# A hybrid decoder step on one core: stages that end before their last stores land, weights loaded a stage earlier, and attention outputs kept turned

## The chip, the core and the metric

The kernel runs as one program on 1 core of one Trainium2 chip. The core has five engines, each with its own in-order queue: TensorE (PE, with its weight loads PEld), VectorE (DVE), ScalarE (ACT), GpSimd (POOL) and SyncE (SP, which here only issues DMA). They meet through semaphores. The core's 16 DMA engines serve the queues of SP, ACT and POOL. The metric is the device time of one execution in microseconds (us); a trace of one profiled execution goes with it.

## What is computed

One step of a two-layer decoder: 1024 prompt rows and 64 sample rows (8 sequences of 8 tokens), 1024 wide, so nine tiles of 128 rows, the ninth half full. Layer 0 mixes by retention, layer 1 by forgetting attention over a shared, paged K/V cache of 4096 past tokens per sample sequence; both also attend over 256 memory rows. Each layer ends with a gated ConvFFN. Cut to its frame, the reference is:

```python
for layer in range(DEPTH):                                   # DEPTH = 2
    a = rmsnorm(h, p['g_mix_pre'][layer])
    if layer < N_A:
        o, S = retention_mixer(a, w_in, w_out, mem_k[layer], mem_v[layer], ret_state[layer], pos)
    else:
        k_sh, v_sh, logf_sh = shared_kv(h, p['g_kv'], p['w_kv_shared'], p['b_f'])
        ...
        o = fox_mixer(a, w_in, w_out, keys, vals, Fq, F, pos, k_pos, mem_k[layer], mem_v[layer])
    h = h + rmsnorm(o, p['g_mix_post'][layer])
    f, buf = conv_ffn(rmsnorm(h, p['g_ffn_pre'][layer]), ...)
    h = h + rmsnorm(f, p['g_ffn_post'][layer])

def fox_mixer(...):       # the same softmax(...) @ v for the memory heads; both side by side, times w_out
    s = q . k / sqrt(64) + F_t - F_s ;  p = softmax(s) ;  o = p @ v
    return jnp.concatenate([o, m], axis=-1) @ w_out
```

All outputs (rows, new K/V, log forget gates, memory K/V, retention and convolution states) are returned in float32. Wide products are made of three products of a high and a low part (`w_hi`·`a_lo`, `w_hi`·`a_hi`, `w_lo`·`a_hi`).

## The kernel before

**Stages.** The program is a row of eleven blocks on all engines, and each block ends with a barrier of all of them. With their stretches in the trace (us): `begin` 0 to 282, `attend_a` to 455, `mix_out` to 594, `ffn_up` to 1077, `ffn_down` to 1369, `project` (shared K/V) to 1541, `queries` to 1694, `attend_b` to 2322, `mix_out` to 2465, `ffn_up` to 2947, `ffn_down` to 3240. Where only one of the two of a kind is meant, `mix_out` 0 belongs to layer 0 and `mix_out` 1 to layer 1, and so for the others.

**How a stage ends and begins.** A stage's last stores go out from SP, POOL or ACT. That engine then waits until they have landed (`stored[s].wait_all` L616 in `project` and L866 in `begin`; L1979 for `y_stored` and L2232 for `state_stored` in `ffn_up`), and only then comes to the barrier. The next block's SP issues first loads, and somewhere among them clears the previous stage's semaphores (`clear_old`, L202 to L204, a row of short instructions).

**ffn_up to ffn_down.** `ffn_up` writes its result as `y_hi` and `y_lo` to DRAM, in 22 groups of 128 columns; `ffn_down` reads them back by tiles of 128 rows. Tile 0 comes in four chunks of the inner dimension (`Y0`, L2305 to L2308), each followed by a load of raw `w_down` into `w_raw`; the weights are split into `w_hi` on ACT and `w_lo` on DVE before PE can use them, and raw slots come free only then.

**project and queries.** `project` loads three row tiles, then the raw weights (two halves of 1 MB into its own `raw`), then the other rows. `queries` loads raw weights, gains, and small tables, and clears old semaphores after these.

**attend_b.** The order of all engines' work is one list, made by merging two lists of units by a fixed ratio of costs (`order`, `merged(..., 8 / 9)`). One list is prompt attention: 64 tiles (a pair of heads by 128 queries): scores, softmax, turned probabilities `p_t`, the product with V (`v`, L3281), and unit `u` (L3287), which turns the output back. The product leaves the output turned in PSUM (head features by queries). DVE copies it to `o_t`, PE transposes it, DVE divides it by the row sums and POOL stores it to `cat`, rows by columns. The last two tiles are the samples' memory heads. The other list is paged attention of the samples: 8 batches of 32 pages, in groups of 4, with K pages in a ring `kr` of 12 slots and V pages in a ring `vr`. SP loads the next page when PE has used the slot (L3048, L3099). The samples' memory K and V come in two halves of four batches through one buffer `fb`: the second half is loaded after the first has been used (L3065, L3069).

**mix_out.** Per tile: load `c` (rows of `cat`), transpose it on PE (`turn_c`, L1129, eight transposes), split it into `c_hi` (ACT) and `c_lo` (DVE), 48 products (L1142 to L1144; 32 for the sample tile), normalise, add the residual, normalise again and transpose the result for `ffn_up` (L1152). The raw output weights come in four parts of 1 MB through two slots of `w_raw`; argument `loaded` says how many are there already. `mix_out` 0 has `loaded` 2 (`attend_a` loads them), `mix_out` 1 has 0, because `w_raw` is given back after `ffn_down` 0 and made again after `attend_b`.

## Time and profile before

| | us |
|---|---|
| median of 3 runs | 3247.2 |
| the three runs | 3245.04, 3247.2, 3250.28 |
| the profiled execution | 3245.23 |
| its span, first to last instruction | 3243.6 |
| TensorE busy in it | 2938.2 (91%) |
| VectorE, ScalarE, GpSimd busy | 1673.1, 1151.7, 628.2 |
| mean granted TensorE clock | 0.949 |

Times in the rows are us from the start of the span. In a timeline each line is an instruction, or a run of alike ones (xN): start, time to the end of the last, engine, line, operation, output<-inputs; in brackets the idle time before it and what ended it. A queue's name with q (SPq) is the issue of DMAs, not their transfer. In the windows each engine has its busy time, then come the granted TensorE clock (1.00 is 2.4 GHz, 0.50 is 1.2 GHz), the mean busy share of the DMA engines, and GB/s.

### The profile page before, as it was taken

The page shows a single profiled execution, that of the slowest core. Times are in us where ns is not written, and L with a number is a line of the kernel's source. Part 1 is how long each engine was busy: PE and PEld are TensorE (multiplying, and loading weights), DVE is VectorE, ACT ScalarE, POOL GpSimd, SP SyncE. Part 2 cuts the span into 40 slices and gives each one's busy share as a digit, 9 for nine tenths or more (in the row PEclk, how much of TensorE's full clock was granted, in tenths as well). Part 3 has the DMA queues.
Part 4 walks back from the last instruction along what each step waited for, and adds up shares of the span by engine and source line. Part 5 has one row for each costly group of instructions (what it writes and reads, how often), then busy time and mean ns, then how long its engine had stood idle before and what let it go on. Part 6 is the DMA issues. An engine that isn't in the chain of part 4 may idle for free. (4 is left out here: it accounts for less than half of the span.)

```text
span 3243.6 us, 55573 instructions
## 1 busy us (share of the span) xinstructions
PE 2938.2 (91%) x20353; PEld 2435.8 (75%) x20353; DVE 1673.1 (52%) x3103; ACT 1151.7 (36%) x2266; POOL 628.2 (19%) x807
## 2 busy tenths in 40 slices
PE   8998879799999699899897988997697999996999
PEld 7886667799999588778783544544387999996887
DVE  5112654899999403220424454443147999995022
ACT  5222453444444302131223444443234444443020
POOL 0110210244444000001000111112202444441000
PEclk9998779899999899989998999998798999998999
DMA  5225353133332658641329999999731333236475
GB/s 220 101 78 160 113 175 117 71 108 107 107 107 88 236 198 301 234 169 52 90 56 356 367 379 339 354 339 368 289 114 74 108 107 99 95 100 244 187 291 196
DMA packets 289877, 591.49 MB, mean 182 GB/s; under 512 B 40769, under 2 KB 167618, under 8 KB 272658
## 3 DMA queue, kind: packets, MB, share of 16 engines
q1 hardware_dynamic: 266490, 533.02, 46.3%
q0 software_dynamic: 15200, 31.49, 2.8%
q10 hardware_dynamic: 7992, 24.41, 1.9%
q8 instruction: 119, 1.95, 0.2%
q14 instruction: 76, 0.62, 0.1%
HBM read 482.11 MB, written 106.71 MB: 182 GB/s over the span
## 5 line engine op out<-in xcount | busy, mean ns | idle before, releaser
L2464 PE MATMUL ps<-ffn_down_w_hi,ffn_down_y_lo 128*128 128x512 f32 x704 | 278.5, 396 | 52.2 <-DMA ffn_down_y_lo<-y_lo 28.6
L2465 PE MATMUL ps<-ffn_down_w_hi,ffn_down_y_hi 128*128 128x512 f32 x792 | 311.0, 393 | 0.0
L2466 PE MATMUL ps<-ffn_down_w_lo,ffn_down_y_hi 128*128 128x512 f32 x792 | 310.8, 392 | 0.0
L2166 PE MATMUL ps<-ffn_up_t_hi,ffn_up_w_hi 128*128 128x272 f32 x1408 | 294.1, 291 | 0.0
L2166 PE MATMUL ps<-ffn_up_t_hi,ffn_up_w_lo 128*128 128x272 f32 x1408 | 292.4, 289 | 0.0
L2103 DVE SCALAR_TENSOR_TENSOR ffn_up_cp<-ffn_up_up,ffn_up_tp,ffn_up_cp 128x1024 f32<-128x1024 f32 x176 | 225.5, 1281 | 11.5 <-DVE ffn_up_cp L2103 11.0
L2166 PE MATMUL ps<-b_lo,ffn_up_w_hi 128*128 128x272 f32 x1056 | 220.9, 291 | 8.5 <-DVE ffn_up_w_lo L2058 8.5
L2201 POOL TENSOR_TENSOR ffn_up_w_lo_whole<-w_raw 128x512 f32<-128x512 f32 x88 | 146.4, 1664 | 419.2 <-POOLq L945 280.3
L2166 PEld LDWEIGHTS ps<-ffn_up_t_hi,ffn_up_w_hi 128*128 128x128 f32 x1408 | 224.7, 191 | 0.0
L2166 PEld LDWEIGHTS ps<-ffn_up_t_hi,ffn_up_w_lo 128*128 128x128 f32 x1408 | 223.3, 191 | 0.0
L2166 PE MATMUL ps<-b_hi,ffn_up_w_hi 128*128 128x272 f32 x1056 | 219.8, 290 | 0.0
L2166 PE MATMUL ps<-b_hi,ffn_up_w_lo 128*128 128x272 f32 x1056 | 218.8, 289 | 0.0
L2006 ACT ACTIVATE ffn_up_cp<-ffn_up_up,ffn_up_tp 128x1024 f32<-128x1024 f32 x88 | 109.5, 1245 | 290.3 <-DVE ffn_up_us L2091 280.0
L2464 PEld LDWEIGHTS ps<-ffn_down_w_hi,ffn_down_y_lo 128*128 128x128 f32 x704 | 134.0, 190 | 84.9 <-DMA ffn_down_y_lo<-y_lo 49.8
L2058 DVE TENSOR_TENSOR ffn_up_w_lo<-w_raw,ffn_up_w_hi 128x512 fp32r<-128x512 f32 x176 | 190.5, 1083 | 1.4 <-ACT ffn_up_w_hi L1983 1.4
L2166 PEld LDWEIGHTS ps<-b_lo,ffn_up_w_hi 128*128 128x128 f32 x1056 | 167.2, 190 | 9.3 <-DVE ffn_up_w_lo L2058 9.3
L2466 PEld LDWEIGHTS ps<-ffn_down_w_lo,ffn_down_y_hi 128*128 128x128 f32 x792 | 150.4, 190 | 31.5
L2465 PEld LDWEIGHTS ps<-ffn_down_w_hi,ffn_down_y_hi 128*128 128x128 f32 x792 | 150.6, 190 | 31.1
L2166 PEld LDWEIGHTS ps<-b_hi,ffn_up_w_hi 128*128 128x128 f32 x1056 | 167.9, 191 | 0.0
L2166 PEld LDWEIGHTS ps<-b_hi,ffn_up_w_lo 128*128 128x128 f32 x1056 | 166.8, 190 | 0.0
L2166 PE MATMUL ps<-b_raw,ffn_up_w_hi 128*128 128x272 f32 x704 | 148.2, 292 | 10.2 <-DVE b_raw L2062 6.2
L2166 PE MATMUL ps<-ffn_up_t_lo,ffn_up_w_hi 128*128 128x272 f32 x704 | 147.2, 291 | 5.9 <-issue 4.9
(396 smaller groups left out, 6427.9 us busy)
## 6 DMA issues: line engine op xcount, KB each, us to landing
attend_b_kr<-in_cache_kt SPq DMA_DIRECT2D x256, 384.0 KB, 5.6
attend_b_vr<-in_cache_v SPq DMA_DIRECT2D x256, 384.0 KB, 6.1
w_raw<-in_w_up SPq DMA_DIRECT2D x44, 1024.0 KB, 5.1
ffn_down_y_hi<-y_hi SPq DMA_DIRECT2D x30, 1408.0 KB, 6.1
ffn_down_y_lo<-y_lo SPq DMA_DIRECT2D x30, 1408.0 KB, 10.4
y_hi<-ffn_up_y_hi SPq DMA_DIRECT2D x44, 576.0 KB, 4.5
y_lo<-ffn_up_y_lo SPq DMA_DIRECT2D x44, 512.0 KB, 5.0
w_raw<-in_w_down SPq DMA_DIRECT2D x44, 512.0 KB, 6.4
```

The costliest lines, as they stand in the source:

```text
L2006: last = nc.scalar.activation(out, src(0), ACT.Identity, scale=tap(f, x, 0), bias=tap(f, x, 3))
L2058: V.tensor_tensor(w_lo[:, w], whole(u, w), f32(w_hi[:, w]), ALU.subtract).then_inc(w_lo_done[w], 1)
L2103: last = V.scalar_tensor_tensor(out=out, in0=src(j), scalar=tap(f, x, j), in1=out, op0=ALU.mult, op1=ALU.add)
L2166: last = nc.tensor.matmul(acc[x][:, j, 0:TC], s, m[:, k, j * TC:j * TC + TC], start=(k == 0 and n == 0), stop=(k == KH - 1 and n == 2))
L2201: G.tensor_tensor(out, m, n, op).then_inc(summed[x], 1)
L2464: nc.tensor.matmul(o, yl, w_hi[:, k], start=(k == 0), stop=False)
L2465: nc.tensor.matmul(o, yh, w_hi[:, k], start=(t == PT and k == 0), stop=False)
L2466: last = nc.tensor.matmul(o, yh, w_lo[:, k], start=False, stop=(k == KF - 1))
```

## The change

1. **Four stages end with stores in flight.** `begin`, `project` and both `ffn_up` hand over their last stores' semaphores (`leave`) instead of waiting; the next stage's SP waits for them (`settle`). In `ffn_down` that is ahead of tile 0's fourth chunk, in `attend_a` and `queries` at `clear_old`, which comes after the first loads and in `queries` moves ahead of the small tables.
2. **Raw weights.** `w_raw` lives to the end of the program. The first `w_kv` weights (2 MB) are loaded at the end of `ffn_down` 0 and not in `project`; the first half of `w_out_b` (two loads, 2 MB) at the end of `attend_b`, so `mix_out` 1 begins with `loaded` 2. `queries`' raw weights and `attend_b`'s `fb` lie in `w_raw`.
3. **attend_b.** The output stays turned. Unit `u` no longer transposes `o_t`; two products of 64 columns each spread the reciprocal sums over the partitions (L3381 of the new code), DVE multiplies `o_t` by them, and POOL stores the turned tile to a new scratch `cat_t`. The reciprocal moves ahead of the copy to `o_t`. The sample memory K/V loads have places of their own for both halves and are issued at prompt tiles 48, 51, 54 and 57. The last batch's V pages 8 to 19 go into key slots that are free by then.
4. **mix_out 1** reads eight of nine tiles from `cat_t` and splits them straight from the loaded tile; only the sample tile is transposed.
5. **ffn_down** sets `eps` on DVE after its first weight split; ACT no longer waits for it first.

The diff, cut to its core:

```diff
...
+    def leave(self, sem, total):
+        if isinstance(sem, Counter):
+            sem.added = total
+            sem, total = sem.sem, sem.base + total
+        self.leaving.append((sem, total))
+    def settle(self, eng):
+        for sem, total in self.late:
+            eng.wait_ge(sem, total)
     def clear_old(self, eng):
+        self.settle(eng)
         for s in self.old_sems:
             eng.sem_clear(s)
@@ -460,10 +482,11 @@
                 made.load(sp, t)
...
-                for half in range(2):
+                for half in range(0 if ready and first(n) else 2):
                     need(sp, lo_done, (n - 1) * KD + half * 4 + 4)
                     sp.dma_start(raw[:, half], at(w, n)[:, half * 4:half * 4 + 4, :]).then_inc(loaded[half], 16)
                 if made and first(n):
+                    g.settle(sp)
...
             for s in range(S):
-                stored[s].wait_all(pool, n_chunks * US * 16 * stores)
+                g.leave(stored[s], n_chunks * US * 16 * stores)
     g.close()
...
+    def is_turned(i):
+        return cat_t is not None and tiles[i] != PT
...
+    def columns_in(i, j):
+        if is_turned(i):
+            return c[:, i % 2].rearrange("p (k r) -> p k r", r=P)[:, j * HK:j * HK + HK]
+        return turned(j)
...
-                sp.dma_start(c[:, i % 2], cat[tiles[i]]).then_inc(c_in[i % 2], 16)
+                if i >= 2 and is_turned(i - 2):
+                    sp.wait_ge(c_lo_done, 2 * (i - 1))
+                elif i >= 2:
+                    sp.wait_ge(c_turned, turns(i - 1))
+                rows_in = cat_t[tiles[i]].rearrange("p k r -> p (k r)") if is_turned(i) else cat[tiles[i]]
+                sp.dma_start(c[:, i % 2], rows_in).then_inc(c_in[i % 2], 16)
...
             def turn_c(i):
+                if is_turned(i):
+                    return
                 pe.wait_ge(c_in[i % 2], 16 * (i // 2) + 16)
...
-            sp.wait_ge(y_stored, 32 * KF)
+            g.leave(y_stored, 32 * KF)
...
+                if k1 == KF:
+                    g.settle(sp)
                 for src, dst in zip(y_in, (y_hi, y_lo)):
...
+                if i == TILES + 2 and w_next is not None:
+                    sp.wait_ge(w_lo_done, 2 * KF)
+                    for half in range(2):
+                        sp.dma_start(first_weights(w_raw)[:, half], w_next[:, half * 4:half * 4 + 4, :]).then_inc(next_in, 16)
+            if w_next is not None:
+                sp.wait_ge(next_in, 32)
...
+            g.clear_old(sp)
             sp.dma_start(bias[:], b_f).then_inc(bias_in, 16)
             sp.dma_start(ids[:], pages.broadcast_to([P, R])).then_inc(ids_in, 16)
             sp.dma_start(page_ids[:], pages).then_inc(page_ids_in, 16)
             for dst, src in ((phys, t_in["phys"]), (later_pages, t_in["later_pages"]), (batch_sel, t_in["batch_sel"])):
                 sp.dma_start(dst[:], src).then_inc(tables_in, 16)
             sp.dma_start(lp[:], cache_f).then_inc(pages_in, 16)
-            g.clear_old(sp)
             for u in order:
                 if u[0] == "w" and u[1] >= RS:
                     load_w(u[1])
...
+    def in_keys(b, j):
...
+    def value_page(b, j):
+        if in_keys(b, j):
+            slot, y = key_home(j)
+            return kr[:, slot * GP + y].rearrange("p c k -> p (c k)")
+        return vr[:, v_fill(b, j)[0]]
...
             def load_mk(j):
-                sp.dma_start(mk_s, cache_mem_kt[j * MB:j * MB + MB].rearrange("b p c m -> p b c m")).then_inc(
-                    mk_s_in, 16)
+                for i in range(MB):
+                    sp.dma_start(mem_of(0, j, i), cache_mem_kt[j * MB + i]).then_inc(mk_s_in[j], 16)
             def load_mv(j):
-                sp.dma_start(mv_s, cache_mem_v[j * MB:j * MB + MB].rearrange("b (m p) c -> p b m c", p=P)).then_inc(
-                    mv_s_in, 16)
+                for i in range(MB):
+                    sp.dma_start(mem_of(1, j, i), cache_mem_v[j * MB + i].rearrange("(m p) c -> p m c", p=P)).then_inc(
+                        mv_s_in[j], 16)
+            MEM_AT = {N_FOX + 3 * x: step for x, step in enumerate(((load_mk, 0), (load_mv, 0), (load_mk, 1), (load_mv, 1)))}
             for x in range(KS // GP):
...
+                    else:
+                        for y in range(GP):
+                            load_v(DB - 1, VS + (i - DB * NG) * GP + y)
                     i = b * NG + x - 1 + 2 * FS
                     if x % 2 == 1 and i < DB * NG:
...
-                elif u[0] == "s" and mem_s(u[1]) and u[1] + 1 < len(tiles):
-                    sp.wait_ge(scores_in, u[1] + 1)
-                    load_mk(u[1] + 1 - N_T)
+                    if n + 1 in MEM_AT:
+                        load, j = MEM_AT[n + 1]
+                        load(j)
+            sp.wait_ge(o_in, N_T + 1)
+            for j in range(2):
+                sp.dma_start(out_weights(w_raw)[:, j], w_next[0][:, j * (KD // 2):(j + 1) * (KD // 2), :]).then_inc(next_in, 16)
             g.clear_old(sp)
             sp.wait_ge(bo_done, DB)
             for h in range(LAST):
                 store_sample(sp, DB - 1, h).then_inc(last_stored, 16)
             sp.wait_ge(last_stored, 16 * LAST)
+            sp.wait_ge(next_in, 32)
         @block.gpsimd
         def _(pool):
...
-                    pool.dma_start(cat[b * P:b * P + P, c * P:c * P + P], o[:, n % 2]).then_inc(o_stored[n % 2].sem, 16)
+                    pool.dma_start(cat_t[b][:, c], o[:, n % 2]).then_inc(o_stored[n % 2].sem, 16)
...
-            def turn_out(n):
+            def spread_sums(n):
+                pe.wait_ge(rsum_done, n + 1)
                 pe.wait_ge(ot_ready, n + 1)
-                nc.tensor.transpose(g.ps[:, OUT, P:2 * P], o_t[:], g.ident[:]).then_inc(o_turned, 1)
+                for s in range(2):
+                    last = nc.tensor.matmul(g.ps[half_of(s), OUT, P:2 * P], rsum[:, s:s + 1].broadcast_to([P, DH]), g.ident[:],
+                                            start=True, stop=True)
+                last.then_inc(sums_spread, 1)
...
-            def keep(n):
-                dve.wait_ge(o_in, n + 1)
-                need(dve, o_turned, n)
-                V.tensor_copy(o_t[:], g.ps[:, OUT, 0:P]).then_inc(ot_ready, 1)
-            def divide(n):
+            def sums_out(n):
                 dve.wait_ge(exp_done, heads_before[n + 1])
-                need(dve, o_done, n)
+                need(dve, sums_spread, min(n, N_T))
                 h = heads_of(n)
                 V.reciprocal(rsum[:, 0:h], sums[:, n % 2, 0:h]).then_inc(rsum_done, 1)
-                dve.wait_ge(rsum_done, n + 1)
...
                     V.tensor_scalar(o_ms[:], g.ps[:, OUT, 0:N_MEM], rsum[:, 0:1], None, ALU.mult).then_inc(o_done, 1)
                     return
-                dve.wait_ge(o_turned, n + 1)
+                dve.wait_ge(ot_ready, n + 1)
+                dve.wait_ge(sums_spread, n + 1)
                 need(dve, o_stored[n % 2], 16 * (n // 2))
-                V.tensor_tensor(o[:, n % 2].rearrange("p (s d) -> p s d", s=2),
-                                g.ps[:, OUT, P:2 * P].rearrange("p (s d) -> p s d", s=2), bc(rsum[:], 2, DH),
-                                ALU.mult).then_inc(o_done, 1)
+                V.tensor_tensor(o[:, n % 2], g.ps[:, OUT, P:2 * P], o_t[:], ALU.mult).then_inc(o_done, 1)
...
```

What moves in the order of the engines, in three places. TensorE in `attend_b`, around the outputs of two prompt tiles (names are output<-inputs, then the shape; `attend_b_p` are probabilities being transposed); before:

```order
4543 L3255 MATMUL ps<-ident,attend_b_p 128x128
4544 L3287 MATMUL ps<-ident,attend_b_o_t 128x128
4545 L3255 MATMUL ps<-ident,attend_b_p 128x128
4546 L3211 MATMUL ps<-ident,attend_b_krow 128x128 x4
4547 L3245 MATMUL ps<-attend_b_k_t,q_t 128x512 x2
```

and after:

```order
4543 L3347 MATMUL ps<-ident,attend_b_p 128x128
4544 L3381 MATMUL ps<-ident,attend_b_rsum 64x128 x2
4545 L3347 MATMUL ps<-ident,attend_b_p 128x128
4546 L3303 MATMUL ps<-ident,attend_b_krow 128x128 x4
4547 L3337 MATMUL ps<-attend_b_k_t,q_t 128x512 x2
```

The transposition of `o_t` is replaced in its place by two products of 64 columns; of the 64 such places 54 stand between transpositions of 128 columns, as here. SP from the end of `attend_b` into `mix_out` 1 (ISA rows are page addresses or cleared semaphores); before:

```order
1823 L3059 DMA attend_b_vr<-in_cache_v 128x768
1824 L204 ISA x51
1825 L3035 DMA cat<-attend_b_om 8x64 x6
1826 L3038 UNCONDITIONAL_BRANCH
1827 L946 UNCONDITIONAL_BRANCH
1828 L950 DMA w_raw<-in_w_out_b 128x2048 x2
1829 L954 DMA mix_out_c<-cat 128x1024
```

and after:

```order
1824 L3142 DMA attend_b_vr<-in_cache_v 128x768
1825 L3222 DMA w_raw<-in_w_out_b 128x2048 x2
1826 L219 ISA x51
1827 L3118 DMA cat<-attend_b_om 8x64 x6
1828 L3121 UNCONDITIONAL_BRANCH
1829 L986 UNCONDITIONAL_BRANCH
1830 L998 DMA mix_out_c<-cat_t 128x1024
```

The two weight loads stand behind the last page and ahead of the sample stores. TensorE in `mix_out` 1 between two tiles; before:

```order
5292 L1144 MATMUL ps<-mix_out_w_lo,mix_out_c_hi 128x512
5293 L1129 MATMUL ps<-ident,mix_out_c 128x128 x8
5294 L1152 MATMUL ps<-ident,mix_out_y 128x128 x8
5295 L1142 MATMUL ps<-mix_out_w_hi,mix_out_c_lo 128x512
5296 L1143 MATMUL ps<-mix_out_w_hi,mix_out_c_hi 128x512
```

and after:

```order
5295 L1189 MATMUL ps<-mix_out_w_hi,mix_out_c_hi 128x512
5296 L1190 MATMUL ps<-mix_out_w_lo,mix_out_c_hi 128x512
5297 L1198 MATMUL ps<-ident,mix_out_y 128x128 x8
5298 L1188 MATMUL ps<-mix_out_w_hi,mix_out_c_lo 128x512
5299 L1189 MATMUL ps<-mix_out_w_hi,mix_out_c_hi 128x512
```

The eight transpositions of `c` are gone; those of the normalised row stay.

## Rows read from the trace of the kernel before

**Rows 1.** The page, busy time of each engine, its share and instructions.
```profile
PE 2938.2 (91%) x20353; PEld 2435.8 (75%) x20353; DVE 1673.1 (52%) x3103; ACT 1151.7 (36%) x2266; POOL 628.2 (19%) x807
```

**Rows 2.** Waits of PE, whole span: total us, how many, longest.
```profile
PE ps L2464 <- DVE ffn_down_w_lo L2400: 23.6, 6, 18.7
...
PE ps L3267 <- DMA attend_b_fb<-in_cache_mem_v: 11.8, 1, 11.8
```

**Rows 3.** Windows of `attend_b`: its steady part, its tail, the longest wait.
```profile
1745.00:2215.00 470.00, 424.14 (x4697) 231.41 (x4695) 228.15 (x779) 201.91 (x490) 65.49 (x126) 0.98 0.97 357
2215.00:2322.00 107.00, 75.26 (x932) 37.48 (x932) 19.16 (x68) 28.80 (x78) 26.87 (x53) 0.87 0.90 327
2265.00:2280.00 15.00, 4.64 (x51) 2.82 (x52) 0.48 (x1) 0.00 (x0) 6.19 (x13) 0.54 0.66 239
```

**Rows 4.** Waits of PE between 1745 and 2215, for pages of V.
```profile
PE ps L3333 <- DMA attend_b_vr<-in_cache_v: 2.2, 3, 1.7
```

**Rows 5.** Timeline from `begin` to `attend_a`: last store, first load.
```profile
282.81 0.54 POOL L864 DMA_DIRECT2D z_a<-begin_z  x1 [4.49 <-ACT begin_z L735]
...
285.58 0.33 SPq L1317 DMA_DIRECT2D attend_a_zq<-z_a  x1
```

**Rows 6.** Timeline from `project` to `queries`: last store, first load.
```profile
1543.42 0.54 POOL L609 DMA_DIRECT2D out_kv<-project_z  x1 [4.38 <-ACT project_z L501]
1546.47 0.34 SPq L2549 DMA_DIRECT2D queries_wf<-in_w_f  x1
```

**Rows 7.** Timeline from `ffn_up` 0 to `ffn_down` 0: last store, first load.
```profile
1087.18 0.37 SPq L1961 DMA_DIRECT2D y_lo<-ffn_up_y_lo  x1
1091.89 0.35 SPq L2307 DMA_DIRECT2D ffn_down_y_hi<-y_hi  x1
```

**Rows 8.** Windows from `ffn_up` 0 to `ffn_down` 0: PE, PEld, DVE, ACT, POOL, clock, DMA.
```profile
1087.00:1091.00 4.00, 0.00 (x0) 0.00 (x0) 0.16 (x1) 0.00 (x0) 0.00 (x0) 0.50 0.91 277
1091.00:1093.00 2.00, 0.00 (x0) 0.00 (x0) 0.35 (x2) 0.95 (x2) 0.00 (x0) 0.50 0.05 8
1093.00:1128.00 35.00, 26.28 (x90) 19.64 (x91) 13.61 (x22) 12.70 (x24) 0.00 (x0) 0.82 1.00 392
```

**Rows 9.** Timeline of ACT at the start of `project`.
```profile
1388.69 5.05 ACT L481 ACTIVATE project_w_hi<-project_raw,project_wg 128x512 fp32r<-128x512 f32 x8 [2.54 <-DMA project_raw<-in_w_kv]
```

**Rows 10.** Timeline of PE at three places of `attend_b`.
```profile
1919.39 0.55 PE L3255 MATMUL ps<-ident,attend_b_p 128*128 128x128 f32 x3
1919.87 1.34 PE L3333 MATMUL ps<-attend_b_vr,attend_b_pt 128*32 128x192 f32 x28
...
2014.35 1.31 PE L3281 MATMUL ps<-attend_b_p_t,attend_b_vrow 128*64 128x128 f32 x20
2015.59 0.66 PE L3255 MATMUL ps<-ident,attend_b_p 128*128 128x128 f32 x4
...
2157.97 0.27 PE L3287 MATMUL ps<-ident,attend_b_o_t 128*128 128x128 f32 x1
```

**Rows 11.** Timeline of PE in `mix_out` 1: transpositions of tiles 2 and 3.
```profile
2353.43 1.03 PE L1129 MATMUL ps<-ident,mix_out_c 128*128 128x128 f32 x8
2354.22 0.47 PE L1142 MATMUL ps<-mix_out_w_hi,mix_out_c_lo 128*128 128x512 f32 x1
...
2367.77 1.60 PE L1129 MATMUL ps<-ident,mix_out_c 128*128 128x128 f32 x8 [2.40 <-DMA mix_out_c<-cat]
```

**Rows 12.** Timeline of `mix_out` 0: first load, first product.
```profile
460.51 0.33 SPq L954 DMA_DIRECT2D mix_out_c<-cat  x1
...
468.60 0.78 PE L1142 MATMUL ps<-mix_out_w_hi,mix_out_c_lo 128*128 128x512 f32 x1
```

**Rows 13.** Timeline of `mix_out` 1: first load, first product.
```profile
2327.18 0.85 SPq L950 DMA_DIRECT2D w_raw<-in_w_out_b  x2
...
2340.81 0.78 PE L1142 MATMUL ps<-mix_out_w_hi,mix_out_c_lo 128*128 128x512 f32 x1
```

**Rows 14.** Groups of PEld between 1745 and 2215: count, busy us, mean ns.
```profile
L3281 PEld LDWEIGHTS ps<-attend_b_p_t,attend_b_vrow 128*64 128x64 f32 x912 | 49.3, 138 | 27.7 <-issue 25.5 <-ACT attend_b_pt L3434 1.7 <-DVE attend_b_gm L3544 0.3
```

More of the change, by code:

```diff
@@ L419, in columns_of_gain, with first_weights, project @@
     return gain.rearrange("o (k p) -> p (o k)", p=P)
-def project(g, a, w, n_chunks, tiles, outs, silu=(), rows=None, gain=None):
+def first_weights(w_raw):
+    return w_raw.rearrange("p (h k c) -> p h k c", h=2, k=KD // 2)
+def project(g, a, w, n_chunks, tiles, outs, silu=(), rows=None, gain=None, w_raw=None):
     nc = g.nc
@@ L431, in project @@
     US = tiles // S
-    raw = g.sb("raw", [P, 2, 4, NC])
+    raw = first_weights(w_raw) if w_raw is not None else g.sb("raw", [P, 2, 4, NC])
+    ready = 0 if w_raw is None else 1
     w_hi, w_lo = g.sb("w_hi", [P, KD, NC], F32R), g.sb("w_lo", [P, KD, NC], F32R)
@@ L477, in split @@
                     if k % 4 == 0:
-                        act.wait_ge(loaded[k // 4], 16 * n + 16)
+                        need(act, loaded[k // 4], 16 * n + (0 if ready else 16))
                     need(act, w_used, (n - 1) * KD + k + 1)
@@ L865, in _ @@
             for s in range(S):
-                stored[s].wait_all(pool, mem_stores[s] + 16 * NA * US)
+                g.leave(stored[s], mem_stores[s] + 16 * NA * US)
     g.close()
@@ L910, in mix_out, with turns, wait_c @@
     low = square
+    def is_turned(i):
+        return cat_t is not None and tiles[i] != PT
+    def turns(i):
+        return 2 * sum(1 for x in range(i) if not is_turned(x))
+    def wait_c(eng, i, j):
+        if is_turned(i):
+            eng.wait_ge(c_in[i % 2], 16 * (i // 2) + 16)
+        else:
+            eng.wait_ge(c_turned, turns(i) + j + 1)
+    def columns_in(i, j):
+        if is_turned(i):
+            return c[:, i % 2].rearrange("p (k r) -> p k r", r=P)[:, j * HK:j * HK + HK]
+        return turned(j)
     def rows(i):
@@ L2231, in _, with ffn_down @@
             pool.dma_start(state_out, s_new[:]).then_inc(state_stored.sem, 16)
-            state_stored.wait_all(pool, 16)
+            g.leave(state_stored, 16)
     g.close()
-def ffn_down(g, w_raw, y_in, w_down, x, post_gain, h_out, n_out):
+def ffn_down(g, w_raw, y_in, w_down, x, post_gain, h_out, n_out, w_next):
     nc = g.nc
@@ L2471, in ffn_down, with queries @@
     g.close()
-def queries(g, a, w, gain, w_f, b_f, pages, page_ids, n_pages, cache_f, t_in, q_t, logf_out, fgt, fg_out):
+def queries(g, a, w_raw, w, gain, w_f, b_f, pages, page_ids, n_pages, cache_f, t_in, q_t, logf_out, fgt, fg_out):
     nc = g.nc
@@ L2998, in f_fill @@
         return i % FS, i // FS + 1
+    next_in = g.sem("next_in")
     k_in = [g.sem(f"k_in{s}") for s in range(KS // GP)]
     v_in = [g.sem(f"v_in{s}") for s in range(VS)]
+    mk_s_in, mv_s_in = ([g.sem(f"{n}{j}") for j in range(DB // MB)] for n in ("mk_s_in", "mv_s_in"))
+    v_late = [g.sem(f"v_late{s}") for s in range(KS // GP)]
     f_in = [g.sem(f"f_in{s}") for s in range(FS)]
@@ L3057, in load_v @@
             def load_v(b, j):
-                slot, _ = v_fill(b, j)
-                sp.dma_start(vr[:, slot], page_at(cache_v, b, j)).then_inc(v_in[slot], 16)
+                there = v_late[key_home(j)[0]] if in_keys(b, j) else v_in[v_fill(b, j)[0]]
+                sp.dma_start(value_page(b, j), page_at(cache_v, b, j)).then_inc(there, 16)
             def load_vc(b):
```

120 lines of the change are left out of this document (72 added, 48 removed).

## The prediction, made before the changed kernel ran

> **What bounds the kernel now.** I read the page's busy times first. TensorE is busy 2938.2 of 3243.6 us [rows 1], so what it does and what it waits for make the time; the other engines matter where they end one of its waits. Next I read its list of waits: the long ones are single events, one for each pair of stages, such as 18.7 us before the first product of `ffn_down` [rows 2]. The change works on those seams. Inside a stage it touches two places: `attend_b`, where TensorE works 424 of 470 us while the DMA engines are 0.97 busy [rows 3], and `mix_out` 1. Of its 46 idle us there only 2.2 end with a page of V [rows 4]; nearly all the others end with ScalarE or VectorE. So in this stretch both TensorE and the DMA engines have almost nothing to spare, and TensorE sets the pace because SP loads a page only when TensorE has freed a slot.
>
> **begin to attend_a.** The last store is issued at 282.81 and takes 0.54 to issue; the next stage's first load follows at 285.58 [rows 5]. Without the wait for landing, the barrier's own steps remain: POOL is free at 283.35, and some 0.5 us later SP can issue. That is 283.9 in place of 285.58: **−1.7**. The settle wait stands in `clear_old`, after the first loads, and the store has landed by then.
>
> **project to queries.** In the same way the last store is issued at 1543.42 and the first load at 1546.47 [rows 6]; without the wait about 1544.7: **−1.8**. SP now waits and clears semaphores ahead of the small tables, so those come some 3 us later. They are read by VectorE behind the gate products, and I cost that at nothing; if that cover were gone it would be those 3 us.
>
> **ffn_up to ffn_down, twice.** The last store is issued at 1087.18, the next stage's first load at 1091.89 [rows 7]. Without the wait the load could go out at about 1088.1, 3.8 earlier. But tile 0 needs far more than the first chunk: from 1093 to 1128 the DMA engines are 1.00 busy, and TensorE works only 26.3 of these 35 us [rows 8]. That stretch is paced by bytes, and a head start is worth only the DMA time that stood idle. From 1087 to 1091 the stores themselves keep the engines 0.91 busy, and from 1091 to 1093 they are 0.05 busy [rows 8]. So the idle time is 4 × 0.09 + 2 × 0.95 = 2.3 us, and I take −2.3, with ends −1.5 and −3.8. Two seams: **−4.6**. SP's new wait stands ahead of the fourth chunk of tile 0; behind it are that chunk and the remaining weights, and TensorE would wait for them. Three chunks have been issued by then, so the stores have landed and the wait is empty.
>
> **ffn_down 0 to project.** ScalarE begins to split weights at 1388.69, after 2.54 idle us that end when they land [rows 9]. With the weights there already, I leave 0.3 of it for its own steps: **−2.2**, ends −1.5 and −2.5. The 2 MB now move in `ffn_down` 0, in its second half, where TensorE is bound by its products; at the 392 GB/s of [rows 8] that is 5 us of DMA, and I cost it at nothing.
>
> **attend_b, the pair of 64 columns.** A transposition of `o_t` goes, two products of 64 columns at once come in its place, 64 times. By the order, 54 of the 64 stand between transpositions of 128 columns, so the array changes shape twice for each. The price of a change: three transpositions with other shapes on both sides take 0.48 from start to next start [rows 10], where eight in a row take 0.79 [rows 11], 0.10 each. So one run costs 0.48 − 0.30 = 0.18 more. Ten pairs of 64 columns take 1.24 until the next transposition [rows 10], 0.24 more than ten times 0.10; if all of that were change of shape, an inserted pair would cost 0.18 + 0.24 = 0.42. I take 0.25, nearer the lower end, since the surplus of ten pairs is mostly that of ten pairs. 64 × 0.25 = 16 us. TensorE idles 10% of this stretch behind ScalarE and VectorE, and some pairs stand just ahead of such a wait and lengthen nothing. I take **+11** as seen; ends 0 (all of it eaten) and 64 × 0.42 = +27. The waits are the same as before: the pair needs the reciprocal, but VectorE now makes it ahead of the copy that the transposition also needed.
>
> The Trainium skill (TensorEngine Tiling (Array Packing), Key Properties) states that changing the tiling mode drains TensorE, which speaks against this edit. The rows show a smaller toll than the word suggests: 0.18 for a run, less than one transposition's own length of 0.27 from start to end [rows 10].
>
> **attend_b, its tail.** From 2215 to 2322 TensorE works only 75.3 of 107 us and the DMA engines move 327 GB/s [rows 3], against 392 when nothing holds them [rows 8]. The longest single wait is 11.8 for the samples' second memory V half [rows 2], and around it (2265 to 2280) the DMA engines are 0.66 busy, so 5 us idle: SP stood behind the first half's use and issued no pages. The change issues those loads some tens of us earlier and has 12 more page slots. The bytes alone would need 107 × 327 / 392 = 89 us, 18 less. But 2 MB of output weights now also go through here, 5.3 us at 392 GB/s, and the stage can't close before they have landed. Between 0 and 18 − 5 = −13 I take **−9**, nearer to the gain, since the 11.8 goes by construction and only a part of it can come back as waits for pages.
>
> **mix_out 1, its start.** Here the first load to first product takes 2340.81 − 2327.18 = 13.6; in `mix_out` 0, which has its weights, 468.60 − 460.51 = 8.1 [rows 12, 13]. That is −5.5. Also the first product no longer waits for a run of eight transpositions at the low clock (1.60 in [rows 11]); since the weights' split runs beside them I count −1 of it. **−6.5**, ends −4.5 and −8.
>
> **mix_out 1, inside.** Tiles 2 to 8 have their transpositions between products; six of these seven go. One costs 0.79 (2353.43 to 2354.22), and tile 3's costs 2.40 of waiting for `c` and about 1.4 for its run [rows 11]. Five at 0.8 are 4.0, with 3.8 for tile 3 that is 7.8. The wait also dropped the clock (the run takes 1.60 to its end against 1.03 for the same eight at 2353.43), and the work behind it that still ran at the low clock I estimate at another 1.2. **−9**, ends −7.5 and −10. What comes next behind the products is the chain to the normalised row that the L1152 transpositions need; one tile's products last 11 us and the chain of the tile before is done by then.
>
> **The sum.** −1.7 − 1.8 − 4.6 − 2.2 + 11 − 9 − 6.5 − 9 = −23.8. The profiled execution took 3245.2, so 3221.4. The median of the runs is 2.0 above it, and so is my number: **3223.4**, written as 3223.
>
> **Rivals.**
> 1. *The pair is hidden.* TensorE's waits for ScalarE and VectorE swallow all pairs, and the tail gains its full 13: −23.8 − 11 − 4 = −38.8, or 3208. For it: 46 idle us in the stretch. Against: most pairs stand inside runs of transpositions, not ahead of a wait.
> 2. *The tail stays bound by bytes.* Pages in the key slots only queue, the weights' 5 us come on top: −23.8 + 9 + 5 = −10, or 3237. For it: share 0.90 over the whole tail. Against: 327 GB/s is not the 392 that the engines reach.
> 3. *The early ends give nothing*, since first loads queue behind the stores that they used to wait for, or the new settle waits hold SP as long: −23.8 + 10.3 = −13.5, or 3234. For it: 0.91 while the stores move. Against: the 0.05 after them.
> 4. *Slower: nothing overlaps across the pair.* In each of the 64 places the last transposition runs out (0.27), two weight loads at 0.14 [rows 14] and two products at 0.27 follow one by one, then a load for the next: 0.27 + 0.28 + 0.54 + 0.14 = 1.23 against two steps of 0.10, about +1.0, or 64 us: −23.8 − 11 + 64 = +29, or 3276. The point from which it decides: the other terms sum to −34.8, so the pair must cost over 0.54, and over 0.65 to be slower by more than can be told. Against: L3281's pairs go at 0.12. The drain that the Trainium skill's page names would be this rival's mechanism.
>
> **How the numbers follow.** Forecast 0.49, rival 1 0.18, rival 2 0.16, rival 3 0.09, rivals 2 and 3 together 0.04 (−23.8 + 14 + 10.3 = about 0), rival 4 0.04. A difference under 0.2% (6.5 us, so from 3240.7 to 3253.7) can't be told from no change here. Faster is the forecast, rivals 1 to 3 without their edges: 0.88; same: rivals 2 and 3 together and those edges: 0.08; slower: 0.04. The range goes from rival 1 to just above rival 2, 3207 to 3239; the forecast's own ends, with two or three terms off at once, are about 3212 and 3235.
>
> **What would show it.** In the changed profile: the first load of `attend_a` about 1.2 after the last store's issue, of `ffn_down` about 1 after; the first product of `ffn_down` earlier but its tile 1 only 2.3 so; no wait on `project`'s raw weights; `attend_b`'s stretch up to the last prompt tile longer by 11, with 0.2 to 0.4 around each pair; no 11.8 wait in its tail, DMA over 350 GB/s there; `mix_out` 1's first product 6 to 8 after its first load and eight runs of transpositions gone. Wrong it would be if the pair's places show over 0.5, if the tail is as long as before, or if SP's settle waits last over 1 us.

## The result, and the profile after

The changed kernel's median is 3220.56 us (five runs, 3210.35 to 3225.37), the kernel before's beside it 3245.04. The ratio is 0.9915 with a 95% interval of 0.9894 to 0.9937. A second comparison on another occasion gave 0.9902 [0.9882, 0.9923]. The forecast was 3223, so time and sign came as forecast. Two terms of the sum did not; their errors largely cancelled, so it is partly luck that the number came this close.

The profiled execution took 3225.37 us. Its page first, beside [rows 1]: TensorE has 128 instructions more, although 64 transpositions of `o_t` and 64 transpositions of `c` are gone. Each float32 product of a pair takes two instructions, so a pair is four.

```profile
span 3223.7 us, 55903 instructions
PE 2957.9 (92%) x20481; PEld 2441.7 (76%) x20481; DVE 1669.5 (52%) x3103; ACT 1151.2 (36%) x2266; POOL 632.1 (20%) x807
```

**Three seams**, timelines of SP, POOL and PE (start, time, then what ended the idle time), against [rows 5 to 7]. They are in order: `begin` to `attend_a`, `project` to `queries`, `ffn_up` 0 to `ffn_down` 0.

```profile
283.38 0.54 POOL L887 DMA_DIRECT2D z_a<-begin_z  x1 [4.49 <-POOLq L688]
283.58 0.33 SPq L1363 DMA_DIRECT2D attend_a_zq<-z_a  x1
288.81 0.66 PE L1562 MATMUL ps<-ident,attend_a_mk 128*128 128x128 f32 x2 [7.82 <-DMA attend_a_mk<-out_mem_k]
...
1542.31 0.54 POOL L632 DMA_DIRECT2D out_kv<-project_z  x1 [4.38 <-ACT project_z L524]
1542.63 0.34 SPq L2605 DMA_DIRECT2D queries_wf<-in_w_f  x1
1547.00 0.49 PE L2650 MATMUL ps<-a_lo,queries_wh 128*12 128x384 f32 x1 [7.34 <-DVE queries_wl L2896]
...
1092.60 0.37 SPq L2007 DMA_DIRECT2D y_lo<-ffn_up_y_lo  x1
1093.51 0.59 SPq L2356 DMA_DIRECT2D ffn_down_y_hi<-y_hi  x1
1098.83 0.79 PE L2520 MATMUL ps<-ffn_down_w_hi,ffn_down_y_lo 128*128 128x512 f32 x1 [16.83 <-DMA ffn_down_y_lo<-y_lo]
```

The rows of TensorE in the kernel before, at the same three places:

```profile
290.10 0.66 PE L1516 MATMUL ps<-ident,attend_a_mk 128*128 128x128 f32 x2 [9.68 <-DMA attend_a_mk<-out_mem_k]
1550.30 0.49 PE L2594 MATMUL ps<-a_lo,queries_wh 128*12 128x384 f32 x1 [9.52 <-DVE queries_wl L2840]
1095.26 0.79 PE L2464 MATMUL ps<-ffn_down_w_hi,ffn_down_y_lo 128*128 128x512 f32 x1 [18.67 <-DVE ffn_down_w_lo L2400]
```

The first loads go out 0.2, 0.3 and 0.9 us after the last store, where they went 2.8, 3.1 and 4.7 after it. TensorE does not get all of that. Its idle time falls from 9.68 to 7.82, from 9.52 to 7.34 and from 18.67 to 16.83. In `begin` to `attend_a`, for example, first load to first product now takes 5.23 us and took 4.52, and the last store, which now shares the DMA engines with these loads, lands 4.5 us after its issue and landed 2.3 after it. SP's new waits cost nothing that shows: in `ffn_down` 0 the fourth chunk is issued at 1099.01, right behind the load ahead of it.

**`project`**, timeline of ACT at its start, against [rows 9]: the split of the weights follows ScalarE's work with no wait, and TensorE's own idle time before its first product fell from 2.14 us to none.

```profile
1388.00 0.60 ACT L330 ACTIVATE a_hi<-ps 128x512 fp32r<-128x512 f32 x1 [0.17 <-PE ps L395]
1388.49 5.00 ACT L504 ACTIVATE project_w_hi<-w_raw,project_wg 128x512 fp32r<-128x512 f32 x8
```

**`attend_b`**, windows (columns as in [rows 3]), then TensorE's waits from 2215 on, then one place of the pair in PE's timeline:

```profile
1745.00:2215.00 470.00, 432.96 (x4837) 234.53 (x4829) 223.69 (x774) 200.38 (x489) 65.19 (x126) 0.99 0.96 354
2215.00:2317.00 102.00, 80.81 (x951) 38.58 (x950) 18.80 (x67) 28.78 (x78) 26.74 (x53) 0.85 0.93 351
2260.00:2280.00 20.00, 16.46 (x205) 6.22 (x197) 2.80 (x10) 3.04 (x8) 14.52 (x30) 0.83 1.04 407
```

```profile
PE ps L3433 <- DMA attend_b_vr<-in_cache_v: 9.9, 9, 3.3
PE ps L3433 <- ACT attend_b_pt L3534: 4.0, 6, 0.7
```

```profile
1927.15 0.66 PE L3347 MATMUL ps<-ident,attend_b_p 128*128 128x128 f32 x4
1927.73 0.44 PE L3381 MATMUL ps<-ident,attend_b_rsum 128*64 128x128 f32 x4
1928.10 0.33 PE L3347 MATMUL ps<-ident,attend_b_p 128*128 128x128 f32 x1
```

The 11.8 us wait for the samples' memory V [rows 2] is gone and the DMA engines are full where they had a hole. What TensorE waits for at the end is now pages, 9.9 us in nine waits.

To compare `attend_b` between traces I use the paged products with V, whose 2048 are the same in every kernel here. From the first to the 1409th is called **steady**, from there to the last **tail** (us):

| trace | steady | tail | together |
|---|---|---|---|
| before, two traces | 415.1, 416.8 | 143.6, 143.2 | 558.6, 560.1 |
| changed, two traces | 419.1, 419.1 | 138.1, 135.7 | 557.2, 554.7 |

A difference of a few us between two such lengths can lie in TensorE's work, in its idle time or in its granted clock. The windows of steady and tail tell these apart (PE's busy time is the second number, its idle time the first less the second). Before, a second trace of before, and the changed kernel:

```profile
1762.55:2177.63 415.08, 374.62 (x4196) 207.23 (x4194) 202.21 (x688) 179.48 (x423) 55.69 (x107) 0.99 0.96 353
2177.63:2321.51 143.88, 108.41 (x1283) 54.36 (x1281) 35.39 (x124) 43.29 (x127) 35.59 (x70) 0.88 0.94 348
1758.75:2175.59 416.84, 376.24 (x4196) 207.31 (x4194) 202.13 (x688) 179.45 (x423) 55.55 (x107) 0.98 0.95 351
1758.86:2177.98 419.12, 386.74 (x4337) 211.59 (x4335) 200.44 (x688) 178.70 (x423) 55.42 (x107) 0.98 0.95 350
2177.98:2316.39 138.41, 113.99 (x1325) 54.99 (x1323) 34.73 (x124) 43.32 (x127) 35.43 (x70) 0.89 0.96 365
```

**`mix_out` 1**, timelines of SP and PE against [rows 11, 13]: first load to first product takes 6.99 us in place of 13.6, and only the sample tile, at 2403.81, still turns its `c`.

```profile
2323.61 0.35 SPq L998 DMA_DIRECT2D mix_out_c<-cat_t  x1
...
2330.60 0.80 PE L1188 MATMUL ps<-mix_out_w_hi,mix_out_c_lo 128*128 128x512 f32 x1 [13.89 <-DVE mix_out_c_lo L1104]
...
2403.81 1.09 PE L1175 MATMUL ps<-ident,mix_out_c 128*128 128x128 f32 x8 [1.21 <-DMA mix_out_c<-cat]
```

The two profiled executions differ by 19.9 us, where the terms of the table further down add up to 25.5. `attend_a` took 172.9 us in this trace and 164.9 in the one of before, with the same 1000 instructions on TensorE, which takes 8.0 of it away; differences of up to 1.2 us in other stages make the other 2.4. The last section returns to `attend_a`.

### The profile page after: what moved, and what is told of

Same layout as the page of the kernel before. It is cut to its first block and busy times, and to the rows that moved or that the text cites. A ratio compares the mean times of both kernels' runs of the same rounds, so it can differ in the third digit from the quotient of the medians.

```text
span 3223.7 us, 55903 instructions
## 1 busy us (share of the span) xinstructions
PE 2957.9 (92%) x20481; PEld 2441.7 (76%) x20481; DVE 1669.5 (52%) x3103; ACT 1151.2 (36%) x2266; POOL 632.1 (20%) x807
```

## The experiments

Each is the changed kernel with one edit, but for `after_again` and `before_again`, which repeat the two kernels for a second trace. Ratios are to the kernel before, timed on the same chip. The interval of every one overlaps with that of the changed kernel (0.9894 to 0.9937), so the readings rest on the traces, not on the whole times.

### pair_next: the pair moved to another place

The reciprocals are made earlier and the pair is issued right behind the tile's own product with V, whose tiles are also 64 columns wide, so that the array changes shape no more often than before the change.

```diff
-                elif u[0] == "u":
-                    spread_sums(u[1])
+                    if not mem_s(u[1]):
+                        spread_sums(u[1])
...
```

> The pair of 64 columns moves from its own unit to right behind the same tile's products with V, which have the same shape, and the reciprocal is made earlier on VectorE, so the array changes shape no more often than it did for those products. Theory (the change of shape is most of what the pair costs, 0.40 us of its 0.57 us between neighbours): the pair costs 0.17, attend_b's stretch between the first and the last V group gets 64 x 0.2 = 13 us shorter in TensorE work, of which some 4 to 10 are seen, so 3211 to 3217 against 3220.6. Rival (the pair fills time in which TensorE would have waited for VectorE anyway): the stage stays within 2 us, 3219 to 3222.

Median 3219.31, ratio 0.9917 [0.9897, 0.9937]: no gain, where the theory had 4 to 10 us. Steady 422.2, tail 136.0. In the steady part TensorE is busy 381.1 us, 5.6 less than in the changed kernel, but idle 41.1, 8.7 more. TensorE's longest waits for VectorE between 1745 and 2215 say why. First the changed kernel, then before, then this one:

```profile
PE ps L3347 <- DVE attend_b_p_t L3613: 2.5, 10, 0.4
PE ps L3381 <- DVE attend_b_o_t L3626: 1.6, 7, 0.2
```

```profile
PE ps L3255 <- DVE attend_b_p_t L3513: 7.6, 21, 0.6
PE ps L3255 <- DVE attend_b_gm L3544: 2.7, 7, 0.5
```

```profile
PE ps L3347 <- DVE attend_b_p_t L3612: 8.5, 19, 0.7
PE ps L3347 <- DVE attend_b_gm L3646: 4.4, 11, 0.6
```

The transpositions of probabilities (L3255 before, L3347 after) wait for VectorE's copy of `p_t`. In its old place the pair stands ahead of some of these waits and fills them; moved away it leaves them open. So the change of shape has a price, but avoiding it brought less than the filled waits had saved. The edit also moves VectorE's reciprocals ahead of its row maxima and makes its copy to `o_t` wait for the pair; how much of the new waits comes from that, no run separates.

### pair_twice: the pair's price doubled

```diff
-                for s in range(2):
+                for s in (0, 1, 0, 1):
```

> The pair's products are done twice, back to back, with the same result. Each extra pair is 0.17 us of TensorE without a further change of shape: 64 x 0.17 = 10.9 us if all of it is seen. Theory (TensorE sets the pace of attend_b's steady part, two thirds of added work are seen): +7, 3228. Rival (waits swallow it): under +3. Rival (the DMA engines set the pace): 0.

Median 3223.79, ratio 0.9920 [0.9897, 0.9944]; steady 423.6, tail 136.7, together 560.2. The whole time lies between the theory and its first rival. The steady part, and beside it that of `wout_late`, whose edit touches nothing there:

```profile
1751.63:2175.20 423.57, 392.35 (x4526) 220.79 (x4524) 202.30 (x688) 179.07 (x423) 55.69 (x107) 0.99 0.95 349
1754.20:2178.62 424.42, 392.77 (x4338) 214.49 (x4336) 200.49 (x688) 178.79 (x423) 55.43 (x107) 0.97 0.94 346
```

The length alone would prove nothing: with one pair the steady part took 419.1 to 424.4 us in the traces, longest where the granted clock was lowest (0.97). But `pair_twice` had the highest clock of all, 0.99, and was still 4.5 us longer than the changed kernel at 0.98. Its second pair, which changes no shape, adds 5.6 us of busy time in spite of that clock, and takes only 1.2 us of idle time away (32.4 to 31.2). So the first pair has used up most of the slack, and TensorE sets the pace there.

### rows_back: the output turned back, stored as rows

This undoes the pair and the turned tiles of `mix_out` 1, and keeps all else.

```diff
-                for s in range(2):
-                    last = nc.tensor.matmul(g.ps[half_of(s), OUT, P:2 * P], rsum[:, s:s + 1].broadcast_to([P, DH]), g.ident[:],
...
+                nc.tensor.transpose(g.ps[:, OUT, P:2 * P], o_t[:], g.ident[:]).then_inc(sums_spread, 1)
...
-        ffn(1, w_raw, 2, d["w_out_b"], h2, h3, tiles(d["y"]), None, cat_t)
+        ffn(1, w_raw, 2, d["w_out_b"], h2, h3, tiles(d["y"]), None)
```

> The outputs are transposed back and stored as rows, and mix_out 1 transposes all nine tiles again; the weights and page loads stay as changed. Theory (the pair costs about 3 us, since it fills waits for VectorE's copies; turned tiles are worth 7.8 inside mix_out 1 and 1 to 2 at its start): attend_b's steady part back to 415 to 417 from 419 to 422, waits for VectorE's copy of p_t back to 7, mix_out 1 longer by 8 to 10: together +5 to +8, 3226 to 3229. Rival (the pair costs its 11): 3218.

Median 3219.3, ratio 0.9934 [0.9910, 0.9957]. The seven runs spread from 3213 to 3235; the median lies where the rival had it and the ratio where the theory had it, so the whole time decides nothing. Steady 414.9, so the pair costs 4.2 us there. But the tail is 142.6 and both together 557.5, as with the pair. The window of its tail, and TensorE's waits for pages in it (2190 to 2310):

```profile
2155.62:2298.55 142.93, 114.56 (x1279) 55.52 (x1281) 34.57 (x124) 43.41 (x127) 35.60 (x70) 0.87 0.94 358
```

```profile
PE ps L3429 <- DMA attend_b_vr<-in_cache_v: 11.2, 11, 3.1
```

TensorE idles 28.4 us of this tail, 4.0 to 4.8 more than in the two traces of the changed kernel. Over the whole tail 13.7 us of it are waits for pages, against 11.6 and 10.7, so pages are about half of what came back. TensorE is also busy as long as with the pairs, at a granted clock of 0.87 against 0.89. So who comes to the tail earlier waits more in it, but this one trace does not show that all 4 us went there. `mix_out` 1 from the last product of `attend_b` to its own end took 137.1 us here, 130.0 in the changed kernel (13.89 + 116.14) and 142.9 before, so in these traces 7.1 of the 12.9 us belong to the turned tiles and 5.8 to the early weights. Its first load to first product takes 8.44 us: of the 6.6 won at this start, the weights bring 5.2 and the turned tile 1.5.

### mem_late: the samples' second memory halves loaded as before

```diff
-                    if n + 1 in MEM_AT:
-                        load, j = MEM_AT[n + 1]
-                        load(j)
+                        load_mk(0)
+                        load_mv(0)
+                    if mem_s(n) and n + 1 < len(tiles):
+                        sp.wait_ge(o_in, n + 1)
+                        load_mv(n + 1 - N_T)
...
```

> The samples' second memory halves keep places of their own, but are issued as late as before, behind the first halves' use; the first are issued together. Theory (SP, held behind these uses, is what left the DMA engines idle for 5 us around the 11.8 wait): a wait of 5 to 12 us for memory V comes back and the tail grows by 4 to 6, 3225. Rival (the key slots alone give pages enough to bridge it): tail within 2 us.

Median 3228.25, ratio 0.9947 [0.9928, 0.9965]; tail 149.1. TensorE's waits from 2190 on have the old one again:

```profile
PE ps L3363 <- DMA attend_b_vrow<-in_cache_mem_v: 12.0, 1, 12.0
PE ps L3437 <- DMA attend_b_vr<-in_cache_v: 6.6, 6, 2.8
```

TensorE idles 34.9 us of this tail, as much as before (35.5) and 10.5 more than in the changed kernel, so the early loads carry the gain in idle time. That the tail is longer here than before (143.4) is busy time, 114.5 us against 108.4: 14 of the 64 pairs lie in it, and the granted clock was 0.85 against 0.88.

### keys_off and keys_off_again: all V pages through the ring of eight

```diff
-        return b == DB - 1 and VS <= j < VS + KS
+        return False
```

(and the loads that belong to it)

> The last batch's V pages go through the 8 slots of their own ring only. Theory (the tail of 138 us is bound by bytes once SP is no longer held by the memory loads, so more slots only queue): tail within 2 us of 136 to 138. Rival (the slots carry the gain): tail back towards 143.

> The changed kernel with every V page of the last group through the ring of eight. If the pages that share the keys' slots cost time, its tail reads 132 to 134 us again, against 135 us or more of the changed kernel, and its ratio lies 0.0008 to 0.0024 below that of the changed kernel on this chip (3 to 8 us). If the first run's lead was the clock, tail and ratio agree with the changed kernel's within 0.0008 (2.6 us).

> The changed kernel once more, beside the one whose V pages all go through the ring. If the two attention stages of 172.9 us (attend_a of the changed kernel) and 164.9 us (of the kernel before) differ only by the granted clock, this trace's attend_a may be anywhere from 155 to 173 us, and attend_b reads again as steady 418 to 421 us and tail 135 to 138 us. If the changed kernel itself slows attend_a, it reads 170 us or more again. Time 3215 to 3227 us, ratio 0.990 to 0.994.

The first gave 3210.86, ratio 0.9893 [0.9872, 0.9915]. In the second comparison this kernel had 3211.67 and 0.9882 [0.9860, 0.9904], the changed kernel beside it 3215.23 and 0.9902 [0.9882, 0.9923]. Both times it leads by about 0.002, but the intervals overlap, so for the whole time a lead is not shown. For the tail it is plainer: 132.9 and 131.9 us against 135.2 to 138.1 in the seven traces that have the key slots, the early memory loads and the turned outputs. The first run's tail is outside both of its expectations; the second run's is within 0.1 us of its first one. The waits for pages after 2215, of the first trace, in which the longest is half as long, and the windows of both tails:

```profile
PE ps L3426 <- DMA attend_b_vr<-in_cache_v: 7.8, 13, 1.7
```

```profile
2173.78:2306.99 133.21, 109.89 (x1324) 53.48 (x1323) 34.70 (x124) 43.32 (x127) 35.44 (x70) 0.94 1.01 381
2181.06:2313.28 132.22, 111.41 (x1324) 56.29 (x1323) 34.69 (x124) 43.38 (x127) 35.49 (x70) 0.91 1.01 384
```

The granted clock is higher here than in most of the seven (0.89 to 0.93), which can be a part of the lead. But the tail moves the same 50 to 51 MB in all these traces, at 381 and 384 GB/s here and at 364 to 372 with the key slots. So twelve more slots for pages bring nothing here, and cost about 4 us of the tail in the mean. By which step they cost it I did not settle.

In the second trace of the changed kernel `attend_a` took 161.5 us, steady and tail 419.1 and 135.7: so the changed kernel does not by itself make `attend_a` slow.

### wout_late: output weights loaded by `mix_out` 1

```diff
-            sp.wait_ge(o_in, N_T + 1)
-            for j in range(2):
-                sp.dma_start(out_weights(w_raw)[:, j], w_next[0][:, j * (KD // 2):(j + 1) * (KD // 2), :]).then_inc(next_in, 16)
...
-        ffn(1, w_raw, 2, d["w_out_b"], h2, h3, tiles(d["y"]), None, cat_t)
+        ffn(1, w_raw, 0, d["w_out_b"], h2, h3, tiles(d["y"]), None, cat_t)
```

> The first half of the output weights is loaded in mix_out 1 again and not at the end of attend_b. Theory: mix_out 1's first product comes 6.6 us later after its first load, attend_b's end gives 1.5 back (the sample stores land sooner after the last product) and its last pages are not touched: +5, 3226. Rival (the 2 MB cost attend_b's tail its 5 us of DMA time): attend_b ends 5 us sooner and all is a wash, 3220.

Median 3224.5, ratio 0.9921 [0.9898, 0.9945]. SP and PE at the start of `mix_out` 1:

```profile
2320.57 0.85 SPq L990 DMA_DIRECT2D w_raw<-in_w_out_b  x2
...
2332.64 0.80 PE L1188 MATMUL ps<-mix_out_w_hi,mix_out_c_lo 128*128 128x512 f32 x1 [17.42 <-DVE mix_out_c_lo L1104]
```

First load to first product is 12.07 us, 5.1 more than with early weights. From the last product of `attend_b` to the first load it is 5.35, where the changed kernel's trace has 6.89: most likely the sample stores land later behind 2 MB of weights. So the early weights are worth 3.5 us between the two stages (17.42 against 13.89), 2.8 to 4.9 over all traces that have them and the turned tiles (12.55 to 14.66), and the tail is not longer for them (136.0 without). The whole time does not tell this from the rival's 3220.

### leave_off: the four stages wait for their last stores again

```diff
-                g.leave(stored[s], n_chunks * US * 16 * stores)
+                stored[s].wait_all(pool, n_chunks * US * 16 * stores)
...
-            g.leave(y_stored, 32 * KF)
+            sp.wait_ge(y_stored, 32 * KF)
```

> The four stages wait again for their last stores; everything else is as changed. By the seams of the two traces: begin to attend_a +1.9, project to queries +2.2, each ffn_up to the end of its ffn_down +2.3 (1.6 and 3.0): together +8.6, 3229. Rival (at ffn_down the whole 3.8 of earlier issue is worth it): +11.6, 3232. Rival (stores and loads share the queues, so nothing): 3221.

Median 3228.32, ratio 0.9932 [0.9913, 0.9951]. TensorE's idle time at the seams is back at 9.51, 9.47, 18.66 and 18.91, against 7.82, 7.34, 16.83 and 17.13: 7.4 us for the four gaps. By the ratios it is 5.5 us, within intervals that overlap. The trace settles the gaps. From TensorE's end in `ffn_up` to its end in `ffn_down` it takes 295.9 and 290.7 us here, where the traces with the early ends take 288.5 to 292.6 and 286.2 to 287.9: the two seams gain something by this measure too, but its spread is too wide to say whether 4.5.

### kv_late: `project` loads its raw weights itself

```diff
-                     at(d["w_kv"], 0) if n_out is not None else None)
+                     None)
```

> The first K/V projection weights are loaded in project again. Theory: project's first product is 2.5 us later and nothing else moves; ffn_down 0 keeps its length within its run to run spread of 1 us. Rival (the 2 MB in ffn_down 0 cost something there): ffn_down 0 gets 1 to 2 us shorter.

One execution, 3214.28 us. TensorE's wait at the start of `project` is back, and its first product there comes 2.4 us later after its end in `ffn_down` 0. `ffn_down` 0, which now carries no loads for `project`, is as long as with them (from TensorE's end in `ffn_up` 0 to its end there 289.0, changed kernel 289.4). The same length spread over 4 us in the other traces, more than the 1 us expected, so a cost of 1 or 2 us could hide in it. But from 1267 on, when these loads go out in the changed kernel, TensorE is busy 101.5 of the next 104 us at a granted clock of 1.00, so there is little that they can have cost.

```profile
PE ps L611 <- DVE project_w_lo L562: 2.0, 1, 2.0
```

### before_again: a second trace of the kernel before

> The kernel before once more, for a second trace. If the steady part of attend_b is set by the order of its work, it reads 414 to 416 us again and the tail 142 to 145 us, so that the changed kernel's +4 and -5.5 us stand; if it moves by 3 us or more from trace to trace, neither difference is told. attend_a may read 155 to 173 us.

3246.07 us; the table above has its `attend_b`. Steady is 416.8, a little over the 416 expected, but moved by less than 3. Between these four traces the differences are 2.3 to 4 us in the steady part and 5 to 8 us in the tail.

One thing was not tried: `attend_b` itself ending with its sample stores in flight. Their source lies in memory that `mix_out` writes, and there was no room left to move it.

## Why the prediction was right, and where it was not

| term | predicted | measured | by |
|---|---|---|---|
| `begin` to `attend_a` | −1.7 | −1.9 | PE's gap |
| `project` to `queries` | −1.8 | −2.2 | PE's gap |
| `ffn_up` to `ffn_down`, both | −4.6 | −4.5 | end of one to end of the other |
| `ffn_down` 0 to `project` | −2.2 | −2.5 | PE's first product |
| the pair, steady part | +11 | +4.0 | steady 415.1 to 419.1 (47 of the 64 pairs) |
| the tail, and the close of the stage | −9 | −4.0 | tail −5.5 (14 pairs in it), last product to first load +1.5 |
| `mix_out` 1, start | −6.5 | −6.6 | first load to first product |
| `mix_out` 1, inside | −9 | −7.8 | 123.97 to 116.14 |
| sum | −23.8 | −25.5 | |

**The seams** came by the reasons given. At `ffn_up` to `ffn_down` the loads went out 3.8 us earlier and the stage ended 2.3 earlier in the mean of the two: bytes paced its first tile, and only idle DMA time could be won. What I had wrong is small: the loads went out within 0.2 and 0.3 us of the last store where I allowed 1.1 and 1.3, and a part of that came back behind them. My rival 3 took 10.3 away, but 2.2 of that are the early weights of `project`, which no store holds up; its own terms sum to 8.1, so 3231.5 and not 3234.

**The pair was mis-sized in the step "ends 0 ... I take +11 as seen".** The price itself was about right. In the steady part, which holds 47 of the 64 pairs, TensorE is 12.1 us busier than in the first trace of before (386.74 against 374.62) and 10.5 busier than in the second, which had the same granted clock: 0.22 to 0.26 for a pair, where I took 0.25. What failed is the share that stays hidden. TensorE idles 32.4 us there in place of 40.5, so 8.1 us were filled, two thirds of the price, against 16 − 11 = 5 in my sum, less than a third. Between 1745 and 2215 its waits for VectorE sum to 13.9 us before and 5.8 after, the same 8.1. So 4.0 us were seen, or 2.3 against the second trace of before. Rival 1 had the right mechanism, and pair_next and pair_twice show its limit: the slack of some 8 us is used once, and a second pair is mostly seen.

**The tail was mis-sized in the step "has 12 more page slots".** I took these slots for a part of the gain; keys_off shows that they cost about 4 us. With them out, the tail's gain is 143.4 − 132.4 = 11 us, near the bound of 13 that I had. The weights' 5 us, which I did place in the tail, appear as 1.5 at the stage's close (0.2 in the second trace). And the two terms are not independent, which my sum assumed. TensorE's idle time in the tail fell by 11.1 us (35.5 to 24.4), but it is busy 5.6 longer there: 14 of the pairs lie in the tail, an estimated 3 to 4 us at 0.22 to 0.26 each, which are part of the 64 behind the +11. And rows_back, which comes earlier to the tail, idles 4 us more in it, about half of that for pages. By the rows, TensorE paces the steady part and bytes pace the end, 1.04 and 407 GB/s in the window 2260 to 2280. Over steady and tail together the changed kernel wins 1.4 us in the first pair of traces and 3.4 over the means of two and two, where I had +11 − 9 = +2; the stage's close took back 1.5 and 0.2 of it. Rival 2 was thus half right: the end of the tail is bound by bytes, but at 407 GB/s, above the 392 I had used as its ceiling (over the whole tail it is 365).

**Rival 4** fell: a pair would have to cost 0.54. In the place shown, 0.37 us pass from the pair's start to the next transposition's, where rows_back has 0.11 from `o_t`'s transposition to the next (in the median of such places 0.37 and 0.16). The Trainium skill (TensorEngine Tiling (Array Packing), Key Properties) states that changing the tiling mode drains TensorE; the trace shows a toll, but a whole pair came to 0.22 to 0.26 us with it, and most of that fell into time in which TensorE waited anyway.

**`mix_out` 1** came by its steps. The 1.2 us missing inside are as much as a new wait of the sample tile, the one that still turns `c`: 1.21 us (2403.81), and 1.1 to 2.2 in every trace with turned tiles, against 0.1 at most where all nine are turned back on TensorE. Probably it comes because the tiles ahead of it now pass faster; no run tested that.

## What to carry to other kernels

Cost an early end by the DMA time that stood idle behind it, not by how much sooner the load is issued: here 3.8 us earlier was worth 2.3. Where TensorE and the DMA engines are both nearly full, add their terms stage by stage, not edit by edit: what one edit saves on TensorE can come back as idle time at the end of the same stage. Before pricing a small instruction, see whether it stands ahead of a wait for another engine, for there a part of it is hidden, once. And before reading a difference of a few us from two traces, compare the granted clock of the stretch in both.

## What the runs showed of the hardware

`attend_a` differs between these kernels only in when its first loads come, yet it took 155.1 to 172.9 us in the thirteen traces of this case; the kernel before itself gave 164.9 and 162.3, the changed kernel 172.9 and 161.5. Over the whole stage the granted clock was 0.68 in the slowest trace and 0.86 in the fastest. First the changed kernel, then rows_back, the whole stage and two windows of 20 us of each:

```profile
288.81:461.68 172.87, 150.84 (x1000) 112.75 (x1000) 100.70 (x249) 76.62 (x287) 35.11 (x69) 0.68 0.52 155
290.00:310.00 20.00, 17.71 (x80) 13.37 (x80) 11.93 (x22) 7.32 (x19) 0.54 (x1) 0.50 0.95 245
370.00:390.00 20.00, 20.00 (x180) 14.79 (x182) 8.21 (x24) 2.80 (x11) 8.55 (x17) 0.60 0.44 144
```

```profile
287.48:442.57 155.09, 121.29 (x1000) 89.55 (x1000) 100.30 (x249) 75.76 (x286) 34.78 (x68) 0.86 0.58 173
290.00:310.00 20.00, 16.47 (x94) 11.92 (x94) 12.40 (x23) 8.96 (x25) 0.54 (x1) 0.71 0.98 247
370.00:390.00 20.00, 17.87 (x236) 14.12 (x235) 13.03 (x37) 6.14 (x25) 11.02 (x23) 1.00 0.47 142
```

The clock moves between its two levels of 1.2 and 2.4 GHz, in mixtures that differ from trace to trace. In the last window TensorE does 180 instructions at 0.60 and 236 at 1.00, in the same 20 us (rows_back is further on in the stage by then). What makes the mixture differ, no run here shows. One stage can so move the whole time by more than half of what the change is worth, and terms of a few us have to be read stage by stage.
